# A two-layer FFN and mixer trunk: another order of the mixer's blocks, values by token, one spread product per head

### What is the reference?

```
x: 512 tokens x 1024, float32; DEPTH = 2 layers, each:
  x += 1/2 SwiGLU(RMSNorm(x))                  FFN, hidden width 2816
  h  = RMSNorm(x);  proj = h @ w_in            z 512, xs 512, B 128, C 128, dt 8, q 512, f 512, i 512, g 512
  x += [SSD(z, xs, B, C, dt) || HGRN2(q, f, i, g)] @ w_out
  x += 1/2 SwiGLU(RMSNorm(x))
then RMSNorm(x)

HGRN2, 8 heads of 64, chunks of 16:
  f = lb + (1-lb) sigmoid(f_raw);  k = (1-lb) sigmoid(-f_raw);  q = silu(q_raw);  v = i
  b = cumsum(log f) in the chunk;  scores = mask((q e^(b-b_ref)) . (k e^(b_ref-b)))
  o = scores . v + (q e^b) . state;  state = decay * state + (k e^(b_last-b)) v^T
  o = RMSNorm per head(o) * silu(g)
SSD, 8 heads of 64, chunks of 64 in the reference: B, C, xs through a causal convolution of 4 taps
  and silu; dt = softplus; decays from a = cumsum(dt * A); y = (C.B * decay) . (x dt) + C . state,
  + d * xs, * silu(z), RMSNorm per group
```

### What was edited?

- The order of the projections becomes f, f, f, dt, f, q, then the values, then q, B, q, C, q, g and the rest as it was. The values of all four head pairs are made in four blocks behind the first q, with tokens on the partitions: the tiles of `hhi` and `hlo` are now the stationary operand and the weights (512 columns of `whi` or `wlo`) the moving one, again 24 products of 512 columns a block, summed in banks 4 to 7. ScalarE evicts them with the token's scale. The `vf` eviction on VectorE, the four transposes for each pair and the copy of each pair's values are gone.
- The work on the keys (`hg_k`, `key_levels`) is parted from that on the queries (`hg_q`, `query_levels`) and comes earlier; the dt sums, the tables of decays and the first keys come before the first q is evicted.
- Scores, contributions and outputs are issued behind whole blocks and no longer inside them. The transposes of B, those of dt and the products C.B come later, each behind a block of its own.
- The spread of an SSD head is one product over 40 rows: rows 0 to 7 of `acbs` hold the high parts, rows 32 to 39 the low ones, and the other rows zeros.

```diff
-PROJ = ([("f", 0), ("f", 1), ("B", 0), ("f", 2), ("dt", 0), ("f", 3), ("C", 0)]
-        + [(k, p) for p in range(NP) for k in ("q", "i")]
-        + [("g", 0)]
+PROJ = ([("f", 0), ("f", 1), ("f", 2), ("dt", 0), ("f", 3)]
+        + [("q", 0), ("q", 1), ("B", 0), ("q", 2), ("C", 0), ("q", 3), ("g", 0)]
         + [(k, p) for p in range(NP) for k in ("xs", "z")]
         + [("g", 1), ("g", 2), ("g", 3)])
-Q0, X0 = 7, 16
 NPROJ = len(PROJ)
 AT = {kp: n for n, kp in enumerate(PROJ)}
 
 
+TURNS = [None, AT["B", 0], AT["C", 0], AT["g", 0]]
+SCORES = [AT["q", 1], AT["q", 2], AT["q", 3], AT["xs", 0]]
+OUTS = [AT["B", 0], AT["C", 0], AT["g", 0], AT["z", 0]]
...
+VALUES_AFTER = 5
+VALUES = 4
 PBLOCKS = []
 for _n, (_kind, _) in enumerate(PROJ):
     PBLOCKS += [(_n, 0, 4), (_n, 4, 8)] if _kind == "B" else [(_n, 0, 8)]
+    if _n == VALUES_AFTER:
+        PBLOCKS += [(-1, 2 * _i, 2 * _i + 2) for _i in range(VALUES)]
...
+        pick2 = sb("pick2", [40, 8], F32R)
...
-        acb_lo = sb("acb_lo", [8, T], F32R)
+        acbs = sb("acbs", [40, T], F32R)
...
-                def hg_copies(p):
-
-                    ready(turned, 2 * p)
+                def keys_copy(p):
+
+                    ready(turned, p)
                     do(kd_tok, kdt[:, 0:TC - 1, :].rearrange("p c n -> p (c n)"), bank(3)[:, 0:T - P], ACT.Copy)
-                    ready(turned, 2 * p + 1)
-                    if p >= 2:
-                        ready(o_done, p - 2)
-                    do(v_tok, vt[:, p % 2, :, :].rearrange("p c n -> p (c n)"), bank(4), ACT.Copy)
+
+                def values_copy():
+
+                    ready(blk, LAST_BLOCK[-1])
+                    for c in range(TC):
+                        do(v_tok, vt[:, c, :], bank(4 + c), ACT.Copy, scale=rt[:, c:c + 1])
...
+                    if n == AT["f", 3]:
+                        for p in range(NP - 1):
                             ready(f_gate, p)
                             do(f_log, b[:, p, :], b[:, p, :], ACT.Ln)
...
+                    if n == VALUES_AFTER:
+                        ready(f_gate, NP - 1)
+                        do(f_log, b[:, NP - 1, :], b[:, NP - 1, :], ACT.Ln)
+                        hi(VALUES0 + NS)
+                        hg_exps(0)
                         ready(f_sum, NP - 1)
                         do(decay, dch[:].rearrange("p a j -> p (a j)"),
                            b[:].rearrange("p a t -> p (a t)")[:, CH - 1:NP * T:CH], ACT.Exp)
+                        hi(VALUES0 + 1 + NS)
+                        hg_exps(1)
                         plain_tanh("q", 0)
+                        hi(VALUES0 + 2 + NS)
+                        hi(VALUES0 + 3 + NS)
+                        values_copy()
+                        keys_copy(0)
...
-                    elif kind == "i":
-                        made(proj_out, tt(vf[:], src, r[:], ALU.mult))
...
+                def key_levels(p):
+
+                    ready(key_mul, 2 * p + 1)
                     if p:
-                        ready(turned, 2 * p - 2)
+                        ready(turned, p - 1)
+                    times(p, ks[:], e4[p % 2][:], to_k, slice(0, TC - 1), slice(0, CT))
+                    times(p, w1[p % 2][:], e4[p % 2][:], f1, slice(0, TC), slice(0, CT // 2))
+                    times(p, w2[p % 2][:], e4[p % 2][:], f2, slice(0, 2 * TC), slice(0, 2), 4)
...
+                def query_levels(p):
+
+                    ready(query_mul, 2 * p + 1)
                     if p >= 2:
                         ready(o_done, p - 2)
+                    times(p, w1[p % 2][:], e3[p % 2][:], f1, slice(0, TC), slice(CT // 2, CT))
+                    times(p, w2[p % 2][:], e3[p % 2][:], f2, slice(0, 2 * TC), slice(2, 4), 4)
+                    times(p, qs[:, p % 2, :], e3[p % 2][:], to_q, slice(1, TC), slice(0, CT))
...
+                    if n in (1, 2):
+                        gate_f(n - 1)
+                    if kind == "dt":
                         dt_first()
+                        gate_f(2)
+                    if n == AT["f", 3]:
+                        gate_f(3)
+                        for p in range(NP - 1):
+                            scan_f(p)
+                        hg_dist(0)
+                        scan_f(NP - 1)
                         dt_rest()
                         hg_k(0)
                         hg_tables()
                         settle()
+                        key_levels(0)
+                        hg_dist(1)
+                        did(dve.tensor_copy(acbs[0:8, :], acb[:]))
+                        settle()
+                        made(acb_split, tt(acbs[32:40, :], acb[:], acbs[0:8, :].bitcast(F32), ALU.subtract))
+                        hg_k(1)
+                    if n == AT["q", 0]:
+                        hg_q(0)
+                        query_levels(0)
+                        ready(cleared)
+                    if n in (AT["q", 1], AT["q", 2], AT["q", 3]):
+                        hg_q(pr)
+                        hg_mask(pr - 1)
+                        hg_states(pr - 1)
+                        if pr == 1:
+                            dt_out()
+                        if pr == 2:
+                            end_weights()
+                        key_levels(pr)
+                        query_levels(pr)
+                    if kind in ("B", "C"):
+                        if kind == "B":
                             ends()
+                        convolve(kind, n)
+                        hg_dist(2 if kind == "B" else 3)
+                        conv_out(kind)
+                        hg_k(2 if kind == "B" else 3)
+                    if n == AT["g", 0]:
                         ready(proj_out, n)
                         silu(("g", 0), g2[:, 0, :], gs[:, 0, :])
+                        cb_mask()
...
+                def values(i, w):
+
+                    q = w % NS
                     for c in range(TC):
+                        for kk in range(2):
+                            k = 2 * i + kk
+                            rows = slice(kk * T, kk * T + T)
+                            mm(bank(4 + c), hhi[:, k, cols_of(c)], whi[:, q, rows], start=k == 0, stop=False)
+                            mm(bank(4 + c), hlo[:, k, cols_of(c)], whi[:, q, rows], start=False, stop=False)
+                            last = mm(bank(4 + c), hhi[:, k, cols_of(c)], wlo[:, q, rows],
+                                      start=False, stop=k == KD - 1)
+                    last.then_inc(blk.sem, 1)
...
-                    ready(proj_out, AT["i", p])
-                    for c in range(TC):
-                        last = pe.transpose(bank(4)[:, cols_of(c)], vf[:, cols_of(c)], ident[:])
-                    last.then_inc(turned.sem, 1)
...
                 def hg_scores_ready(p):
 
                     ready(level, 6 * p + 4)
-                    if p:
+                    if p == 0:
+                        ready(v_tok, TC - 1)
+                        ready(dt_sum)
+                    elif p < 3:
                         ready(score_masked, 2 * p - 1)
                     else:
                         ready(cb_masked, 1)
...
-                        pick = identr[0:8, k:k + 1].to_broadcast([8, P])
-                        mm(bank(4 + h), pick, acb_hi[:], start=True, stop=False)
-                        mm(bank(4 + h), pick, acb_lo[:], start=False, stop=True).then_inc(sums.sem, 1)
+                        mm(bank(4 + h), pick2[:, k:k + 1].to_broadcast([40, P]), acbs[:],
+                           start=True, stop=True).then_inc(sums.sem, 1)
...
+                    if n < 0:
+                        values(k0 // 2, w)
+                        if k1 == KD:
+                            hg_turn(0)
+                        continue
                     if k0 == 0:
                         ready(proj_out, n - 3)
                     for k in range(k0, k1):
                         norm_steps(1, n, k)
-                        if n in (10, 12, 14, 16) and k == SCORES_FROM:
-                            hg_scores_ready((n - 10) // 2)
-                        if n in (11, 13, 15, 17) and k == 6:
-                            hg_outs_before_ready((n - 11) // 2)
+                        if k == KD - 1 and n in SCORES:
+                            hg_scores_ready(SCORES.index(n))
+                        if k == KD - 1 and n in OUTS:
+                            hg_outs_before_ready(OUTS.index(n))
                         last = products(bank(n % 3), w % NS, k - k0, h_tile(k), k == 0, k == KD - 1)
-                        if k == k1 - 1:
-                            last.then_inc(blk.sem, 1)
-
-                        if n in (10, 12, 14, 16):
-                            for c in SCORES_AT[k]:
-                                hg_scores((n - 10) // 2, c)
-                        if n in (11, 13, 15, 17) and k == 4:
-                            hg_outs_inside((n - 11) // 2)
-                        if n in (11, 13, 15, 17) and k == 6:
```

(160 more changed lines are left out.)

102 lines of the change are left out of this document (16 added, 86 removed).

### What does the profiler show before the change?

One profiled execution on the slowest core, in us unless ns is written; L12 is line 12 of the kernel. 1 busy time (PEld: TensorE's weight loads), 2 busy tenths in 40 slices (PEclk: granted clock), 3 DMA queues, 4 the chain that ended last, 5 costly groups with the idle time before them and its releaser, 6 DMA issues.

```text
span 2051.6 us, 29158 instructions
## 1 busy us (share of the span) xinstructions
PE 1999.3 (97%) x10684; PEld 1640.8 (80%) x10684; DVE 811.8 (40%) x1274; ACT 660.1 (32%) x903; POOL 850.7 (41%) x362
## 2 busy tenths in 40 slices
PE   8999999979999999999999999999799999999999
PEld 6888888867778888888888888888577788888888
DVE  7222211597786322221142222117868762222112
ACT  4323222343443232323232322224334332322222
POOL 4544445442224344444434444444322244444453
PEclk9999999989999999999999999999899999999998
DMA  4322233221112232233322223322111122223332
GB/s 145 113 100 95 88 104 95 83 73 53 53 61 83 82 102 92 96 93 95 106 94 92 100 93 95 95 87 93 52 63 52 52 93 94 100 93 100 95 94 91
DMA packets 55816, 181.66 MB, mean 89 GB/s; under 512 B 8369, under 2 KB 10417, under 8 KB 55729
## 3 DMA queue, kind: packets, MB, share of 16 engines
q1 hardware_dynamic: 55728, 180.52, 27.1%
HBM read 178.40 MB, written 2.10 MB: 88 GB/s over the span
## 4 chain that ended last, share of the span: by engine, by line
PE 87%; DVE 9%; issue 3%; ACT 1%; DMA 0%; SPq 0%; DVEq 0%; ACTq 0%
PE ps L1215 28%; PE ps L1216 27%; PE ps L1217 27%; DVE acc L832 1%; PE ps L1374 1%; DVE xs L871 1%; DVE lm L1022 0%; DVE b L835 0%; PE ps L1415 0%; PE ps L1491 0%; ACT th L491 0%; PE ps L1230 0%; DVE b L839 0%; DVE t L830 0%; DVE g L819 0%
## 5 line engine op out<-in xcount | busy, mean ns | idle before, releaser
L418 POOL TENSOR_TENSOR wlo<-raw,whi 128x1024 fp32r<-128x1024 f32 x348 | 848.4, 2440 | 1190.0 <-ACT whi L451 626.9
L1215 PE MATMUL ps<-hhi,whi 128*128 128x512 f32 x1840 | 730.5, 397 | 0.0
L1216 PE MATMUL ps<-hlo,whi 128*128 128x512 f32 x1840 | 720.8, 392 | 0.0
L1217 PE MATMUL ps<-hhi,wlo 128*128 128x512 f32 x1840 | 720.5, 392 | 0.0
L1215 PEld LDWEIGHTS ps<-hhi,whi 128*128 128x128 f32 x1840 | 348.9, 190 | 79.8 <-issue 7.2
L1217 PEld LDWEIGHTS ps<-hhi,wlo 128*128 128x128 f32 x1840 | 348.2, 189 | 73.9
L1216 PEld LDWEIGHTS ps<-hlo,whi 128*128 128x128 f32 x1840 | 348.7, 190 | 70.1
L451 ACT ACTIVATE whi<-raw 128x1024 fp32r<-128x1024 f32 x168 | 177.4, 1056 | 358.5 <-PE ps L1217 358.5
L1215 PE MATMUL ps<-ahi,whi 128*128 128x512 f32 x704 | 273.9, 389 | 0.0
L1216 PE MATMUL ps<-alo,whi 128*128 128x512 f32 x704 | 273.9, 389 | 0.0
L1217 PE MATMUL ps<-ahi,wlo 128*128 128x512 f32 x704 | 273.9, 389 | 0.0
(11 more groups left out here) (225 smaller groups left out, 1389.6 us busy)
## 6 DMA issues: line engine op xcount, KB each, us to landing
raw<-in_up SPq DMA_DIRECT2D x168, 512.0 KB, 3.2
raw<-in_mix SPq DMA_DIRECT2D x66, 512.0 KB, 3.2
raw<-in_dn SPq DMA_DIRECT2D x64, 448.0 KB, 3.3
raw<-in_dn SPq DMA_DIRECT2D x32, 512.0 KB, 3.5
raw<-in_lead SPq DMA_DIRECT2D x12, 512.0 KB, 3.3
stage<-in_x SPq DMA_DIRECT2D x4, 512.0 KB, 7.0
out<-stage SPq DMA_DIRECT2D x8, 256.0 KB, 2.6
raw<-in_mix SPq DMA_DIRECT2D x4, 256.0 KB, 2.5
```

The source lines that it names most:

```text
L418: pool.tensor_tensor(wlo[:, q, :], raw[:, q, :], whi[:, q, :].bitcast(F32), ALU.subtract).then_inc(split.sem, 1)
L1215: mm(dst, whi[:, q, s], mh, start=start, stop=False)
L1216: mm(dst, whi[:, q, s], ml, start=False, stop=False)
L1217: return mm(dst, wlo[:, q, s], mh, start=False, stop=stop)
```

### What were the times without the change?

| | |
|---|---|
| time, median of 3 runs | 2055.16 us |
| profiled execution, its own time | 2053.32 us |
| its span | 2051.6 us |
| TensorE matmuls, busy | 1999.3 us (97%) x10684 |
| VectorE busy | 811.8 us (40%) |
| ScalarE busy | 660.1 us (32%) |
| GpSimd busy | 850.7 us (41%) |
| granted TensorE clock, mean | 0.983 |
| chain that ended last | PE 87%, DVE 9%, issue 3%, ACT 1% |

### What happened to the run time?

About level: a run takes 0.45% less time than it did.

| | before | after |
|---|---|---|
| time, median of 5 runs | 2055.16 us (2054.82 to 2055.42) | 2046.04 us (2041.47 to 2047.51) |
| ratio of the two | | 0.9955, 95% interval 0.9944 to 0.9966 |
| profiled execution, its own time | 2053.32 us | 2046.51 us |
| its span | 2051.6 us | 2044.7 us |

What follows compares the result with a forecast made beforehand. TensorE was taken to bound most of the mixer, except a stretch from 430 us where it waits for VectorE. 18 + 5.7 + 3.6 = 27 us, less 2 us, gave 25 us: 2030 us, range 2019 to 2045 us.

Steps and rivals of the forecast that it cites:

- The stall in the first chain: TensorE's waits on VectorE for first keys and scores: with the clock loss, about 9 us a layer back, 18 in all.
- its low clock: Reduced TensorE clock around those waits: some 5 us a layer lost, counted within the 9 us a layer to come back.
- Removed transposes: TensorE in the mixers: 32 transposes of the values removed outright, 5.7 us.
- Removed spread products: SSD heads on TensorE: 16 spread products removed, at 0.22 us each, another 3.6 us.
- New small waits in the q, B, q, C pairs: Blocks where VectorE now also convolves: 2 us taken off the gain.
- The fear that this part would turn the change into a loss: VectorE falls behind in those pairs, 4 us waits at scores, 12 us at the first; near 2061 us; slower: chance 0.04.

### Why was the prediction right on the side and wrong on the size?

The change made the kernel 9.1 us faster (2055.16 to 2046.04 us); 25 us were forecast, with a range that ended 1.0 us below the time.

**The stall in the first chain was to shrink and its low clock to vanish: the stall only moved, and the clock stayed low. This is the main cause.** TensorE waits in each layer for VectorE's chain from the gates of f to the first keys and queries. The forecast left 8 us a layer of waiting (3 us for the first keys, 5 us for the first scores) and took the rest of the waiting and all of the low clock around it as gained, 9 us a layer, 18 us in all. Measured from the norm's spread to the turn of xs, where the HGRN2 part ends, TensorE's waits fell from 13.0 to 10.0 us in the first layer and from 14.2 to 11.4 us in the second, and the low clock cost more than before (below). About 3 us of the 18 came.

Why the waits stayed: the chain from the copy of the norm to the first query's levels became 2.8 us shorter (65.3 to 62.5 us in the first layer), where about 6 had been expected. It lost the evictions and convolutions of B and C and the first values, some 9 us, but in front of the first q's eviction came the second pair's distances and keys and the split of the dt sums, 3.7 us. The four value blocks stand ahead of the first keys, and there they do their work: the keys are waited for 3.5 us in place of 8.9. But TensorE then stops to turn these keys, and from there it has one block beside VectorE's 12.8 us of work: a second wait of 6.1 us in the first layer and 7.7 us in the second. With the second pair's work alone moved behind the first query's levels the kernel took 2037.74 us, 8.3 us less. With the gates' reciprocals cut by 11.7 us a layer it took 2034.72 us, and the second wait was still 6.1 us; in the kernel before the same cut left the 8.9 us for the first keys as they were (2045.22 us). So what keeps this stall is the order on VectorE behind the first keys, and not the sum of its work ahead of them; the forecast had added both into one chain and set it against four blocks.

**GpSimd in the chain was left out.** Two steps of VectorE of 0.7 us take 2.8 us each while GpSimd splits two blocks of weights, 4.2 us of the 12.8. The page "SBUF — State Buffer" of the Trainium skill (section "SBUF: two separate sides") says that the port pair which the two share goes to whichever starts first, for its whole instruction, and that a VectorE operation with two inputs in SBUF is shut out by a GpSimd operation that reads SBUF. The trace agrees: GpSimd starts at 448.41 us and the first of the two steps at 448.84 us, both steps read two tiles of SBUF, and each is 2.0 to 2.2 us longer, near GpSimd's 2.35 us for one block. The kernel before has the same loss ahead of its first keys, where the same operation takes 0.75 us in the changed one:

```profile
445.04 2.87 DVE L903 SCALAR_TENSOR_TENSOR e<-km,par,e 128x512 f32<-128x512 f32 x1
447.83 2.82 DVE L905 SCALAR_TENSOR_TENSOR e<-km,par,e 128x512 f32<-128x512 f32 x1
```

So the collision moved with the stall; no run shows what the chain would be without it.

**The low clock did not go.** Each stretch's busy time of TensorE, times the share of the clock missing in it, is an estimate of what the low clock cost. In the changed kernel the clock was 0.83 from 440 to 450 us, with TensorE busy for 6.94 us, and 0.81, 0.50, 0.50 and 0.82 in the four stretches of 5 us behind, with 0.27, 4.88, 4.92 and 5.00 us busy. That makes 7.0 us, 5.8 of them behind the second wait. The kernel before lost 5.7 us from 430 to 465 us, most of it in these two:

```profile
430.00:440.00 10.00, 7.19 (x39) 5.69 (x38) 9.86 (x15) 3.57 (x5) 5.62 (x1) 0.66 0.00 0
455.00:460.00 5.00, 5.00 (x16) 4.14 (x15) 4.96 (x12) 0.80 (x2) 0.00 (x0) 0.50 0.01 3
```

In the second layer, by stretches of ten microseconds from 1440 us, it is 5.9 us in the changed kernel and 4.3 us before. The forecast had some 5 us a layer back here: this is the step that missed by most. A shorter stall did little for it: with the stall at 2.4 us the clock was still 0.60 and then 0.50 for ten microseconds, and 6.5 us were lost from 440 to 465 us. With the stall before the first scores filled by the block of B, and the second pair moved, the clock was 1.00 from 450 to 460 us, but TensorE waited 4.7 us further on and the kernel took 2038.26 us.

**Removed transposes: the term was too large.** 5.7 us were forecast, the busy time of 32 transposes. Four of them hold TensorE for 0.36 us at full clock. Timeline of the kernel before, TensorE, the second pair:

```profile
476.53 0.49 PE L1353 MATMUL ps<-ident,ks 128*128 128x128 f32 x3
476.86 0.60 PE L1357 MATMUL ps<-ident,vf 128*128 128x128 f32 x4
477.22 0.47 PE L1215 MATMUL ps<-hhi,whi 128*128 128x512 f32 x1
```

From 476.86 to 477.22 is all that goes away with them; with one group of four at half clock (0.7 us) that makes 1.8 us a layer, 3.6 us in all. The four are busy for 0.60 us, but the next product starts 0.36 us after them: the ends overlap.

**Unbroken blocks: a gain that the forecast did not have.** The small products of the heads stood inside the blocks and now stand behind them. In the kernel before:

```profile
460.68 0.39 PE L1217 MATMUL ps<-hhi,wlo 128*128 128x512 f32 x1
461.00 0.33 PE L1374 MATMUL ps<-e,e 64*32 64x32 f32 x32
...
462.50 0.50 PE L1215 MATMUL ps<-hhi,whi 128*128 128x512 f32 x1
462.83 0.39 PE L1216 MATMUL ps<-hlo,whi 128*128 128x512 f32 x1
```

Inside a block the next product starts after 0.23 us; at such a break it is 0.32 us on the way in and 0.33 us on the way out, 0.2 us more for both. Up to the turn of xs the first mixer has 26 places where a block goes on behind small products in the kernel before and 9 in the changed one. That is an estimate of 3.4 us a layer, near 7 us in all; no run tests it alone. So much of the 9.1 us came by luck, from a step that the forecast put at nothing.

**Removed spread products: they were not on the path.** 3.6 us were forecast, 16 products at 0.22 us. TensorE's list did become shorter by 0.5 us a head pair, as the timelines of before and after show:

```profile
531.39 0.49 PE L1450 MATMUL ps<-acb_hi,identr 8*128 8x512 f32 x1
531.73 0.39 PE L1451 MATMUL ps<-acb_lo,identr 8*128 8x512 f32 x1
531.97 0.39 PE L1450 MATMUL ps<-acb_hi,identr 8*128 8x512 f32 x1
532.20 0.39 PE L1451 MATMUL ps<-acb_lo,identr 8*128 8x512 f32 x1
532.52 0.50 PE L1215 MATMUL ps<-hhi,whi 128*128 128x512 f32 x1
```

```profile
526.11 0.72 PE L1510 MATMUL ps<-acbs,pick 40*128 40x512 f32 x2
526.76 0.50 PE L1253 MATMUL ps<-hhi,whi 128*128 128x512 f32 x1
```

But in the SSD stretch TensorE waits for states, for the head norm and for ScalarE's squares. In the first layer of the kernel before these waits are

```profile
PE ps L1477 <- DVE st L1034: 2.6, 2, 1.5
PE ps L1513 <- ACT sqb L491: 1.7, 1, 1.7
```

and they grew from 4.3 to 7.0 us. With each product issued twice they fell back to 4.4 us, and the kernel took 2040.99 us, no slower than the 2046.04 us with single ones. Why the waits grew by more than the products saved stays open.

**New small waits in the q, B, q, C pairs: fewer than allowed for.** 2 us were taken off; the trace shows 0.2 us a layer, and VectorE keeps up there with the convolutions. The fear that this part would turn the change into a loss did not come true.

In sum, by the two profiles: the head, up to the turn of xs, gave 12.8 us in both layers, where 18 + 5.7 were forecast. Of these, 5.8 us are waits, the low clock took some 3 back, and the other 10 are TensorE's own shorter list: the transposes' 3.6 us and the unbroken blocks. The part behind it, from the turn of xs to the next norm, took 4.2 us back, where 3.6 were to be gained.

### What carries over to other kernels?

A wait is priced by the work between two meetings of the engines: list for each stretch between them what either side has to do, and fill or empty that stretch; work put ahead of a meeting does not help behind it. Before an operation is moved to the front of a list that others wait on, ask whether the next meeting needs it: 3.7 us of the second pair's work placed there cost 4 us a layer. Where a stall will stay, do not count the low clock around it as gained: here it came back only where the stall was gone. Price a removed matmul by the start of the next instruction, not by its busy time, and ask what its engine waits for a few microseconds later: there the saving can turn into waiting, as with the spread products.

### What did the runs show of the hardware?

In the first layer a stall of TensorE of 2.4 us was followed by ten microseconds at a clock of 0.60 and 0.50, and one of 6.1 us by ten at 0.50 and five at 0.82: shortening the stall gave back the stall, and by the estimate above 0.5 us of clock. Where a block filled that stall, the clock was 1.00 for the ten microseconds from 450 us.

The mean granted clock differs between executions of one kernel. Of the kernel with a block more ahead of the first scores one run took 2037.47 us at a mean of 0.986, and the others 2046.49 to 2050.02 us at 0.980 to 0.982. Of the changed kernel one run took 2041.47 us and the others 2045.04 to 2047.51 us, but its clock, 0.983, is that of three of the others, so there the clock does not explain it. Which stretch it was in those two runs no profile shows.
